# Five norms' totals of squares summed by two fp32r passes instead of an fp32 product

### What is the reference?

```python
def rms_norm(x, g):
    xf = x.astype(jnp.float32)
    y = xf * lax.rsqrt(jnp.mean(xf * xf, axis=-1, keepdims=True) + NORM_EPS)
    return (y * g.astype(jnp.float32)).astype(x.dtype)

def conv_ffn(x, w_up, conv_w, conv_b, w_down):
    u = causal_depthwise_conv(x @ w_up.astype(x.dtype), conv_w, conv_b)
    g, val = jnp.split(u, [FFN_DIM], axis=-1)
    return (jax.nn.gelu(g) * val) @ w_down.astype(x.dtype)
...
    hf = rms_norm_2(x, g_ffn)
    x = x + jnp.square(jax.nn.relu(hf @ w_up)) @ w_down
```

### Which lines change?

The total of squares of norms 3 to 7 is copied by ScalarE to an fp32r tile and the rest is subtracted by VectorE to a second one. TensorE multiplies both with an fp32r matrix of 1/1024 into the same bank. In the second convolutional network and in the two squared-ReLU networks `root` is called on TensorE after the second product instead of the first one (in the two mixers (norms 4 and 6) it stays behind the values), and on ScalarE the conversions of two further slabs are placed ahead of the root.

```diff
-        means = sb("means", [P, 2, P], F32R)
+        means = sb("means", [P, 3, P], F32R)
...
+        sum_parts = (hid[:, 30, :], hid[:, 31, :])
...
             def root(m):
-                T.wait_ge(summed, (m, 7))
-                T.wait_ge(ready, "ones")
-                wait_bank(7)
-                sum_over(7, ("root", m), one1024, [tmp[:, 0, :]])
+                if m > 2:
+                    T.wait_ge(low, ("sum", m))
+                    wait_bank(7)
+                    sum_over(7, ("root", m), mean1024, sum_parts)
+                else:
+                    T.wait_ge(summed, (m, 7))
+                    T.wait_ge(ready, "ones")
+                    wait_bank(7)
+                    sum_over(7, ("root", m), one1024, [tmp[:, 0, :]])
                 free[7] = (rooted, ("root", m))
...
# TensorE, network
-                            if first and m != 1:
+                            if c == 0 and half and m != 1:
                                 root(m)
...
# TensorE, squared-ReLU network
-                        if c == 0:
+                        if c == 1:
                             root(5 + 2 * L)
...
# ScalarE, square
+                if c == 7 and 2 < m < 8:
+                    A.wait_ge(summed, (m, 7))
+                    take_high(sum_parts[0], tmp[:, 0, :], ("sum", m))
...
# ScalarE, network
                             if c == 0 and half == 0:
+                                if m == 3:
+                                    weights(("up", L, 0, 1))
+                                    weights(("up", L, 1, 0))
                                 root(m)
...
# ScalarE, squared-ReLU network
                         if c == 0:
+                            weights(("up2", L, 1))
+                            weights(("up2", L, 2))
                             root(m)
...
# VectorE, chunk
+                    if c == 7 and m > 2:
+                        take_low(sum_parts, tmp[:, 0, :], ("sum", m))
...
+            ve.memset(mean1024.bitcast(F32), 1.0 / 1024)
```

More of the change, by code:

```diff
@@ L167, in program @@
         one1024, one128, one1 = (ones[:, i, :] for i in (0, 2, 3))
-        mean256, mean128 = means[:, 0, :], means[:, 1, :]
+        mean256, mean128, mean1024 = (means[:, i, :] for i in range(3))
         eps = tiny[:, 0:1]
```

### What did one profiled run look like?

How to read it: one execution, slowest core, us unless ns; L and a number is a source line. 1 busy time by engine, 2 the same in 40 slices (tenths; PEclk the granted TensorE clock), 3 DMA queues, 4 the chain that set the end, 5 groups by cost and what they waited for, 6 DMA issues and landing times.

```text
span 2783.6 us, 32431 instructions
## 1 busy us (share of the span) xinstructions
PE 2763.9 (99%) x12938; PEld 2257.7 (81%) x12938; DVE 1257.0 (45%) x2102; ACT 1246.1 (45%) x1821; POOL 1225.6 (44%) x545
## 2 busy tenths in 40 slices
PE   9999999999999999999999999999999999999998
PEld 8876888888888888887778888888877788888887
DVE  4676552544675535337666432021266674320112
ACT  4665442434864334334774343143346744442331
POOL 3222444444554444443555444444434564444443
PEclk9999999999999999999999999999999999999999
DMA  4221332332232323332222323333332223232332
GB/s 153 92 69 61 94 102 92 100 100 96 91 98 96 102 91 100 101 101 86 69 76 84 103 95 99 99 96 95 105 91 77 69 84 99 91 100 98 98 98 76
DMA packets 74726, 259.25 MB, mean 93 GB/s; under 512 B 9856, under 2 KB 9856, under 8 KB 74576
## 3 DMA queue, kind: packets, MB, share of 16 engines
q1 hardware_dynamic: 73280, 255.08, 28.8%
q10 hardware_dynamic: 1296, 2.10, 0.2%
HBM read 254.95 MB, written 2.13 MB: 92 GB/s over the span
## 4 chain that ended last, share of the span: by engine, by line
PE 95%; DVE 2%; ACT 1%; issue 0%; DMA 0%; POOL 0%; SPq 0%; DVEq 0%; ACTq 0%
PE ps L467 28%; PE ps L468 28%; PE ps L469 28%; PE ps L543 2%; PE ps L574 2%; PE ps L557 1%; PE ps L600 1%; PE ps L602 1%; PE ps L601 1%; PE ps L523 1%; PE ps L524 1%; PE ps L525 1%; ACT pbuf L1024 0%; PE ps L478 0%; ACT w_hi L964 0%
## 5 line engine op out<-in xcount | busy, mean ns | idle before, releaser
L2106 POOL TENSOR_TENSOR w_lo<-raw,w_hi 128x1024 fp32r<-128x1024 f32 x469 | 1130.7, 2413 | 1475.9 <-ACT w_hi L964 1475.7
L467 PE MATMUL ps<-xs,w_hi 128*128 128x512 f32 x2176 | 859.4, 395 | 1.6 <-DVE xs L1477 1.6
L468 PE MATMUL ps<-xs,w_hi 128*128 128x512 f32 x2176 | 847.1, 389 | 0.0
L469 PE MATMUL ps<-xs,w_lo 128*128 128x512 f32 x2176 | 847.0, 389 | 0.0
L964 ACT ACTIVATE w_hi<-raw 128x1024 fp32r<-128x1024 f32 x470 | 494.7, 1054 | 626.5 <-PE ps L469 589.7
L467 PE MATMUL ps<-hid,w_hi 128*128 128x512 f32 x1316 | 514.5, 391 | 0.0
L469 PE MATMUL ps<-hid,w_lo 128*128 128x512 f32 x1316 | 512.2, 389 | 0.0
L468 PE MATMUL ps<-hid,w_hi 128*128 128x512 f32 x1316 | 512.1, 389 | 0.0
L467 PEld LDWEIGHTS ps<-xs,w_hi 128*128 128x128 f32 x2176 | 408.5, 188 | 95.6 <-issue 7.8
L468 PEld LDWEIGHTS ps<-xs,w_hi 128*128 128x128 f32 x2176 | 408.6, 188 | 87.4 <-issue 3.8
L469 PEld LDWEIGHTS ps<-xs,w_lo 128*128 128x128 f32 x2176 | 408.5, 188 | 85.4
(11 more groups left out here) (238 smaller groups left out, 2572.1 us busy)
## 6 DMA issues: line engine op xcount, KB each, us to landing
raw<-in_weights SPq DMA_DIRECT2D x470, 512.0 KB, 3.5
btab<-in_rel SPq DMA_DIRECT2D x8, 256.0 KB, 3.7
out<-tmp ACTq DMA_DIRECT2D x8, 256.0 KB, 2.0
hT<-in_x SPq DMA_DIRECT2D x3, 512.0 KB, 7.3
btab<-in_heads SPq DMA_DIRECT2D x6, 256.0 KB, 3.8
tmp<-in_heads SPq DMA_DIRECT2D x6, 256.0 KB, 3.8
common<-in_fixed SPq DMA_DIRECT2D x1, 642.0 KB, 10.6
hT<-in_x SPq DMA_DIRECT2D x2, 256.0 KB, 4.2
```

What stands on the lines that cost most here:

```text
L467: pe.matmul(banks[bank][:], wh, rh, start=(k == 0), stop=False)
L468: pe.matmul(banks[bank][:], wh, rl, start=False, stop=False)
L469: last = pe.matmul(banks[bank][:], wl, rh, start=False, stop=(k == len(specs) - 1))
L2106: gp.tensor_tensor(w_lo[:, n % NPAIR, :], raw[:, n % NRAW, :], w_hi[:, n % NPAIR, :].bitcast(F32), ALU.subtract).then_inc(*w_low.tick(n))
```

### What were the times without the change?

| what | value |
|---|---|
| time, median of 3 runs | 2784.26 us (2784.07 to 2786.84) |
| the profiled execution's own time | 2785.39 us |
| its span | 2783.6 us |
| granted TensorE clock, mean | 0.998 |
| TensorE (PE) busy | 2763.9 us, 99% |
| TensorE weight loads (PEld) busy | 2257.7 us, 81% |
| VectorE (DVE) busy | 1257.0 us, 45% |
| ScalarE (ACT) busy | 1246.1 us, 45% |
| GpSimd (POOL) busy | 1225.6 us, 44% |
| share of PE in the chain that ended last | 95% |

### What happened to the run time?

Run time stayed within half a per cent, up by 0.15%.

| | before | after |
|---|---|---|
| median of 20 runs each | 2786.07 us (2784.07 to 2787.21) | 2789.79 us (2788.43 to 2790.88) |
| ratio after to before | | 1.0015, 95% interval 1.0009 to 1.0021 |
| span of the profiled execution | 2783.6 us | 2788.0 us |
| granted TensorE clock, mean | 0.998 | 0.998 |

The change made the kernel about 4 us slower (0.0015 x 2786 us, with an interval of 2.5 to 5.9 us). The two profiled spans differ by 4.4 us at the same clock, so the loss can be looked for in the traces.

A forecast was written before the change was run, and what follows sets the result against it. TensorE, busy for 99% of the span, was taken as the bound. 5.0 us lost on late slabs less 2.05 saved by shorter sums, about +3 us on 2784.26, gave 2787.0 us, with 2781.5 to 2790.0 for 8 times in 10.

The forecast's parts named there:

- The wait that a late slab causes in each squared-ReLU network: Norms 5 and 7: the slab converted after the later root is ready 1.1 us after TensorE wants it.
- slabs converted too late behind a later root: Norms 3, 5 and 7: the moved sum delays root and scaling, so later weight slabs reach TensorE late; 5.0 us lost.
- five sums save 2.05 us: Norms 3 to 7: two fp32r passes take 0.45 us instead of 0.86, saving 5 x 0.41 = 2.05 us.
- stays where it was: First norms of the two hybrid layers (4 and 6): the sum is not moved there.
- 2.8 + 2 x 1.1 = 5.0 us lost: TensorE stalls on late slabs: 2 and some 0.7 us in the second network, 1.1 us in each squared-ReLU network.
- the conversion was expected at about 832.6 us: Norm 3: the sixth product's slab, converted at 826.85 before, comes at about 832.6, stalling TensorE 2 us.
- the root was expected 7.1 us later: Squared-ReLU networks: the table load falls behind the later slab's conversion, so the root comes 7.1 us later.
- The other side: ScalarE and VectorE clear their backlog about 2 us sooner, no slab is late, full 2 us kept: 2782.2 us.

### Why was the prediction too low: the mechanism right, two terms mis-sized?

- **Result against forecast.** The forecast was a loss of about 3 us (5.0 lost, 2.05 saved), with 0.87 on "within 0.2%" and the time at 2787.0 us. Measured were 2789.79 us against 2786.07 us: a loss of 3.7 us by the medians, a ratio of 1.0015 (1.0009 to 1.0021), within 0.2% but clear of zero. The time forecast was 2.8 us too low, and the measured time is only 0.2 us below the upper end of the range. 1.8 us of this is the starting point: the three runs known at first had a median of 2784.26 us, and 20 runs one of 2786.07, so that the 2787.0 us forecast lay only 0.9 us above the kernel before as 20 runs measured it. The remaining 1 us is mis-sized terms of the sum.

- **The steps that failed.** The wait that a late slab causes in each squared-ReLU network was put at 1.1 us; it cost 1.56 and 1.57 us with only the sum and the conversions moved. And all five shorter sums were counted as saved time, 2.05 us; three of them were, 1.3 to 1.4 us in all. That the time would be lost on slabs converted too late behind a later root was forecast rightly.

- **The main cause of the loss, shown.** Five shorter sums were bought with a later root at three norms, and TensorE then waited for weight slabs that ScalarE converted too late: 4.7 us of new waits on GpSimd, which takes a slab over from ScalarE, where the kernel before had none at these places. With only the move made (whole fp32 sums, behind the second product) the kernel took 2790.57 us against 2785.45 and had 4.2 us of such waits. With only the split made (sums behind the first product) it took 2783.82 us and had none. With the whole change, but the conversion for the sixth product placed directly behind the root (norms 5 and 7) or the first activation (norm 3, where the next slab is moved up too), it took 2785.39 us; the waits at norms 5 and 7 were gone although the root was just as late. What each norm cost against the kernel before, in us, read from conversions of the same weight slab ahead of it and behind it in one trace of each kernel (negative: gained):

| kernel | norm 3 | norm 4 | norm 5 | norm 6 | norm 7 | together |
|---|---|---|---|---|---|---|
| only the split | -0.01 | 0.04 | -0.45 | -0.46 | -0.46 | -1.34 |
| only the move | 2.34 | -0.02 | 1.56 | 0.02 | 1.57 | 5.47 |
| the whole change | 2.33 | -0.02 | 1.16 | -0.44 | 1.14 | 4.17 |
| the whole change, conversions earlier | 1.24 | 0.04 | -0.45 | -0.46 | -0.46 | -0.09 |

- **Why a late root delays weights.** On ScalarE the conversions of later slabs stand behind the squares, activations and copies of earlier products, and these wait for the reciprocal. At norm 7 the slab for the sixth product was converted at 2451.74 us, 11.56 us after the root began, although ScalarE stood idle from 2440.9 to 2445.1 us and the earlier place let it run 3.07 us after the root. The Trainium skill, "PSUM — Partial Sum Buffer", section "Engine vs sequencer instructions", states that ScalarE's queue is strictly first in, first out; by that rule the conversion could not overtake the waiting square, and this trace agrees.

- **The term "five sums save 2.05 us" was too large.** The chain confirms the 0.41 us of one sum (0.45 us against 0.86), and norms 5, 6 and 7 kept it. But at norm 4 nothing was gained: the reciprocal there is set by a slab conversion, a table load and the root, not by the sum, and TensorE spent the saved time waiting for it (0.7 us instead of 0.3). The traces of the kernel before and after show a difference of 2.71 us at norm 4's reciprocal (1223.99 and 1226.70) and of 2.69 us behind it. At norm 3 nothing was gained either: with only the split made the sum came before its low part was ready, and behind the second product the saved time went into the wait for the late slab. So 1.3 us were saved, not 2.05. That the sum "stays where it was" at norms 4 and 6 was right; that a shorter sum in front of a wait is a gain was not.

- **The term "2.8 + 2 x 1.1 = 5.0 us lost" was too small.** With only the move made the three norms cost 2.34, 1.56 and 1.57 us, together 5.5. At norm 3 the forecast holds net of the 0.41 us counted as saved there (2.8 - 0.41 = 2.4, measured 2.33), and the conversion was expected at about 832.6 us and came at 832.81. At norms 5 and 7 each wait is listed with 1.3 us in the kernel after and costs some 0.3 us more, since the matmuls behind a wait start slower (0.34 and 0.24 us apart instead of 0.23, at norm 3's first wait); that was left out of the sum.

- **One step was wrong and hardly showed.** At norm 7 the root was expected 7.1 us later; measured from the reciprocal's start it was 13.60 us later, of which 3.41 had been lost ahead of that norm, so 10.2. The conversion that was put ahead of the root has to wait for a slab of the running products to be released. One slab was taken to be one product, which holds at norm 3; in the hybrid layers a slab ends in the middle of a product, so this conversion began 2.8 us after the sum's end (2437.80 against 2434.98), and the root stood behind it. TensorE reaches the awaited slab half a product later for the same reason. Two errors of about 3 us nearly cancelled: that the wait came out near what was forecast is luck.

- **The other side.** That ScalarE and VectorE would catch up 2 us sooner, and no slab would be late, did not happen at any of the three norms: each has new waits.

In sum: -1.3 + 5.5 is +4.2 us by the traces, which agrees with the 0.0015 of the ratio. The forecast by the same terms was -2.05 + 5.0.

### What carries over to other kernels?

An operation taken out of the busiest engine's stream is worth its duration only where no wait ends behind it. Before a result is moved later, list what stands behind its consumers in the program order of each other engine: work for the future (loading or converting weights) that is queued behind a wait for that result becomes late with it, and here, at two norms of three, it could be placed in the gap in which that engine waits anyway, at no loss. Work placed ahead of a result must not wait for anything later than the result itself; check where the buffer that it waits for is really released.

### What was not expected of the hardware?

After a wait TensorE took some ten matmuls to get back to its pace: at norm 3 starts were 0.34 and 0.24 us apart behind the wait, against 0.23, and a wait listed as 1.88 us cost 2.2.

One VectorE multiplication of two 128x512 tiles took 2.31 us beside a GpSimd subtraction, against 0.69 us for the same line elsewhere. The Trainium skill, "GPSIMD Engine Reference", section "1. Specifications", says that GpSimd shares its SBUF interfaces with VectorE and gets in the way of VectorE instructions with two SBUF inputs; this case agrees, in the kernel with the earlier conversions (836.88 us).

The table load ahead of the root took 1.28 us, and the root began 0.02 us after its end. The Trainium skill, "ScalarE: Activation LUTs", section "What ACT_TABLE_LOAD costs", gives about 1283 ns for the load, which this trace confirms, and about 1380 ns of draining beside it, of which this trace shows nothing at norm 7.
